# One queue or two for the expert weights: w2 loads moved from GpSimd's queue to SyncE's

**Trace summary.** One profiled execution on the slowest core, in us unless ns is written; L12 is line 12 of the kernel. 1 busy time (PEld: TensorE's weight loads), 2 busy tenths in 40 slices (PEclk: granted clock), 3 DMA queues, 4 the chain that ended last, 5 costly groups with the idle time before them and its releaser, 6 DMA issues.

```text
span 1617.8 us, 19110 instructions
## 1 busy us (share of the span) xinstructions
PE 1478.1 (91%) x8210; PEld 1081.7 (67%) x8210; DVE 501.7 (31%) x875; ACT 194.6 (12%) x317; POOL 79.3 (5%) x81
## 2 busy tenths in 40 slices
PE   5999999999999899988988977999999999999985
PEld 4888888888888798978864437645454545455441
DVE  7220038057225542423453035111202020212204
ACT  0000222013010321222000000100011010101000
POOL 0000000000000030312000000000000000000000
PEclk9999999999999796979889995999999999999998
DMA  9441444344341000000026820688796969697881
GB/s 300 156 156 52 126 135 152 109 156 156 110 150 53 0 1 1 1 0 1 1 104 245 354 83 1 259 335 343 310 383 269 429 269 424 272 392 305 354 341 65
DMA packets 90491, 297.43 MB, mean 184 GB/s; under 512 B 4704, under 2 KB 70496, under 8 KB 70976
## 3 DMA queue, kind: packets, MB, share of 16 engines
q1 hardware_dynamic: 81728, 229.46, 37.4%
q0 software_dynamic: 8704, 67.11, 10.4%
HBM read 294.46 MB, written 2.10 MB: 183 GB/s over the span
## 4 chain that ended last, share of the span: by engine, by line
PE 86%; DVE 8%; issue 2%; DMA 2%; ACT 1%; DVEq 0%; SPq 0%; ACTq 0%; PEldq 0%
PE bank L422 20%; PE bank L816 13%; PE bank L794 7%; PE bank L866 7%; PE bank L723 6%; PE bank L415 5%; PE bank L853 4%; PE bank L437 3%; PE bank L621 3%; PE bank L629 2%; PE bank L628 2%; PE bank L806 2%; DMA mem<-w 1%; PE bank L673 1%; PE bank L453 1%
## 5 line engine op out<-in xcount | busy, mean ns | idle before, releaser
L422 PE MATMUL bank<-mem 128*128 128x256 f32 x1664 | 361.1, 379 | 0.0
L422 PEld LDWEIGHTS bank<-mem 128*128 128x128 f32 x1664 | 315.7, 190 | 44.0 <-issue 1.4
L816 PE MATMUL bank<-mem 128*32 128x512 f32 x512 | 227.6, 598 | 2.3 <-DVE mem L1523 2.3
L816 PEld LDWEIGHTS bank<-mem 128*32 128x32 f32 x512 | 54.0, 110 | 150.8 <-issue 144.9
L794 PE MATMUL bank<-mem 128*32 128x256 f32 x2048 | 118.9, 381 | 17.3 <-DVE mem L1545 9.3
L794 PEld LDWEIGHTS bank<-mem 128*32 128x32 f32 x2048 | 86.3, 109 | 59.0 <-issue 38.6
L866 PE MATMUL bank<-mem 128*128 (+1 forms) x512 | 119.0, 389 | 1.9 <-DVEq L1555 1.9
L723 PE MATMUL bank<-mem 128*128 128x512 f32 x256 | 114.5, 610 | 4.2 <-DMA mem<-w_out 4.2
L866 PEld LDWEIGHTS bank<-mem 128*128 128x128 f32 x512 | 114.0, 311 | 2.0 <-DVEq L1555 2.0
L1523 DVE TENSOR_TENSOR mem<-mem,bank 128x64 f32<-128x64 f32 x32 | 7.1, 221 | 325.8 <-ACT mem L1073 325.8
L723 PEld LDWEIGHTS bank<-mem 128*128 128x128 f32 x256 | 50.1, 197 | 67.4 <-issue 67.4
(11 more groups left out here) (287 smaller groups left out, 1384.8 us busy)
## 6 DMA issues: line engine op xcount, KB each, us to landing
mem<-w SPq DMA_DIRECT2D x64, 2048.0 KB, 13.4
mem<-w_in SPq DMA_DIRECT2D x32, 2048.0 KB, 8.8
mem<-w POOLq DMA_DIRECT2D x32, 2048.0 KB, 10.1
mem<-w_out SPq DMA_DIRECT2D x16, 1024.0 KB, 9.0
mem<-x SPq DMA_DIRECT2D x2, 1024.0 KB, 6.1
mem<-x SPq DMA_DIRECT2D x1, 2048.0 KB, 11.5
out<-mem SPq DMA_DIRECT2D x2, 1024.0 KB, 4.0
mem<-lora SPq DMA_DIRECT2D x1, 1536.0 KB, 13.3
```

What stands on the lines that cost most here:

```text
L422: last = mm(bank[b][:, c * T:(c + 1) * T], RING[b][:, k, c * P:(c + 1) * P], HT[:, k, :], start=(k == 0), stop=(k == K - 1), skip_group_ch ...
L816: last = mm(bank[3 + n][32 * b:32 * b + 32, :], HD[s][:, f, :], WD[s][:, f, n * 512:(n + 1) * 512], start=(f == 0), stop=(f == 1), skip_gr ...
```

**Old kernel.**

- median of 3 runs: 1621.75 us (1619.52 to 1622.92)
- profiled execution, own time: 1619.52 us
- its span: 1617.8 us
- TensorE matmul busy (PE): 1478.1 us, 91%
- VectorE / ScalarE / GpSimd busy: 501.7 / 194.6 / 79.3 us
- hardware DMA queue (SyncE's): 229.46 MB, 37.4% of 16 engines' span
- software DMA queue (GpSimd's): 67.11 MB, 10.4%
- chain that ended last: PE 86%, DVE 8%, issue 2%, DMA 2%, ACT 1%

**Reference program.**

```python
def _hier_moe(x, group_w, group_b, expert_w, expert_b, w1, w3, w2):
    ...
    hid = jax.nn.silu(jnp.einsum('td,edf->tef', xt, w1)) * jnp.einsum('td,edf->tef', xt, w3)
    y = jnp.einsum('tef,efd->td', hid * gates[..., None], w2)
```

**Modification.** All loads of w2 go from GpSimd's program into SyncE's. In the loop over later experts SyncE now waits for `wu_free`, issues w1 and w3 of an expert, waits for `wd_free`, issues w2 of the same expert, and only then turns to the next expert. The first two loads of w2 move too: that of expert 1 stands behind the w_out row 13, that of expert 0 behind the last w_out row. GpSimd's loop and the semaphore `wd_go` go.

```diff
-        pg_mixed, wd_go = sem("pg_mixed"), sem("wd_go")
+        pg_mixed = sem("pg_mixed")
...
+            def load_down(e, s):
+                sp.dma_start(WD[s].unsqueeze(1), w2v[:, e, :, :]).then_inc(wd_in[s], 16)
+
             for k in range(K):
...
                 elif k == 10:
                     load_up(slice(1, 2), 1)
+                elif k == 13:
+                    load_down(slice(1, 2), 1)
                 elif k == 14:
                     sp.dma_start(RWT, router.rearrange("(p k) n -> p k n", k=K)).then_inc(rw_in, 16)
+            sp.wait_ge(wo_tile, 2)
+            load_down(slice(0, 1), 0)
+
             def later_experts(r):
 
                 def load(b, use, e):
                     s = b % 2
                     sp.wait_ge(wu_free[s], use)
                     load_up(e, s)
+                    sp.wait_ge(wd_free[s], use)
+                    load_down(e, s)
...
                     for b in range(2):
                         sp.wait_ge(wu_free[b], r * 16)
                         load_up(slice(b, b + 1), b)
+                        sp.wait_ge(wd_free[b], r * 16)
+                        load_down(slice(b, b + 1), b)
                     later_experts(r)
...
-            def load_down(e, s):
-                pool.dma_start(WD[s].unsqueeze(1), w2v[:, e, :, :]).then_inc(wd_in[s], 16)
-
-            def later_experts(r):
-
-                def load(b, use, e):
-                    pool.wait_ge(wd_free[b % 2], use)
-                    pool.sem_inc(wd_go, 1)
-                    load_down(e, b % 2)
...
-            pool.wait_ge(wo_mm, 11)
-            load_down(slice(1, 2), 1)
-            pool.wait_ge(wo_tile, 2)
-            load_down(slice(0, 1), 0)
-            later_experts(0)
...
```

**Forecast.** TensorE was taken to bound the expert stage; 1.9 + 14.5 + 0.7 = 17.1 us against a gap of 16.4 gave 0.7 to 0.8 us per round, 6 us over eight. Forecast 1628 us, range 1619 to 1640.

**After the run.** Slower: a run takes 0.88% more time than it did.

| | before | changed |
|---|---|---|
| median | 1621.78 us | 1636.82 us |
| ratio | 1 | 1.0088, 95% interval 1.0063 to 1.0112 |
| span of the profiled execution | 1617.8 us | 1630.1 us |
| first up product to the end of the span | 1617.8 - 1021.51 = 596.3 us | 1630.1 - 1014.48 = 615.6 us |

The change costs 14 us (0.88%; 10 to 18 us by the interval). One execution of the changed kernel, 1797.35 us at a mean granted clock of 0.81 against 0.94 in the others, counts in the median but not in the ratio. The difference of the two spans, 12.3 us, isn't that cost: the stages ahead of the experts, whose products are the same, ended 7.0 us earlier in this execution of the changed kernel. The last line of the table is the fairer comparison of two traces: 19.3 us more in the expert stage.

The account below looks back on a forecast made before the run.

Parts of the forecast that it names:

- Nothing to gain: Expert stage: up products waited only 0.6 us for transfers, 2 times in 2048, so the change removes almost nothing from TensorE's path.
- A stall at the fourth up product in every round: Fourth expert's w1 and w3, requested after the first down product and behind w2, land late: 0.7 to 0.8 us each round.
- The size of a stall in the loop: Ahead of each fourth up product: 17.1 us needed against a gap of 16.4 us, a stall of 0.7 to 0.8 us.
- 1.9 us until bytes flow: Start of the late loads: bytes flowed 1.9 us after the first up product ended, taken for the late request too.
- 14.5 us of transfer: Three loads ahead of the fourth up product: 6.29 MB at the hardware queue's 433 GB/s take 14.5 us.
- 0.7 us behind the last byte: End of the late loads: some 0.7 us more after the last byte, from an issue landing after 7.4 us.
- Eight equal rounds: Expert stage: the stall of 0.7 to 0.8 us occurs in each of eight rounds, giving 6 us.
- The costly side of the range: Opposite miss, at the fourth up products: a lower transfer rate makes each stall 2 us and the time 1638 us.
- a case of 400 GB/s: Three transfers in a row at 400 GB/s instead of 433: each stall 2 us, time 1638 us; no chance of its own.

**Why the prediction had the right cause and less than half of the cost.**

**What the loss is.** It is the order of the requests in SyncE's program. In the changed kernel w1 and w3 of each round's fourth expert are asked for only after the round's first down product, and behind the 2 MiB of w2. TensorE reached the fourth up product 16.4 us after that down product before the change, and the 6.29 MB land after 17.8 us; in the last round, which has no gathers between its products, it got there after 13.3 us, and they land after 18.7 us. With the same single queue but the requests in the order in which TensorE frees the buffers the kernel took 1620.79 us, ratio 1.0002 (0.9989 to 1.0016), and no up product waited for a transfer; with the two queues of before and only the wait added it took 1632.49 us, ratio 1.0081. So the shared queue by itself costs nothing that these runs can tell (at most 0.16%, 2.6 us); in the traces it only makes the stalls behind a late request longer (15.9 and 17.1 us of waiting in two traces with one queue, 9.2 us with two).

**Nothing to gain: right.** The forecast said that the path could gain almost nothing, since up products waited only 0.6 us for transfers. With the order put right, moving w2 to SyncE's queue moved the time by 0.02% (-0.11 to 0.16%).

**A stall at the fourth up product in every round: right in place and cause.** The forecast said that w1 and w3 of the fourth expert, asked for behind the first down product and behind w2, land just too late. The trace shows eight waits for weights, 17.1 us in all, each ahead of the fourth up product. When w1 and w3 were asked for ahead of w2, behind the same wait, 0.8 us of waiting was left and the time was 1622.7 us.

**The size of a stall in the loop: too small.** The forecast added 1.9 us until bytes flow, 14.5 us of transfer and 0.7 us behind the last byte, 17.1 us against a gap of 16.4, and so a stall of 0.7 to 0.8 us. Measured in one round: 17.8 us, of which by estimate 1.5, 15.2 and 1.1 us. The transfer was the term sized too small: it was taken at 433 GB/s, the rate of a slice in full flow, but the stream started slower, with 315 GB/s in the 2 us from 1266 us, and averaged 414. In a second trace of the changed kernel the loop's seven idle times were 1.43 to 1.70 us, 1.52 us in the mean, 1.2 us above the 0.3 us that lies there anyway. A sum that comes out within a few per cent of its gap carries its errors over whole: 0.7 us in 17 doubled the stall of that round.

The Trainium skill, "DMA: Bandwidth & Descriptors", section "Anatomy of one DMA — SWDGE (gpsimd) path", fits, for one load from GpSimd's queue, 2.0 us plus the bytes at 436 GB/s; an estimate from it for 6.29 MB, which three loads from SyncE's queue carry here, is 16.4 us. From the first of the three requests (1264.39 us) to the product that needs them (1282.09 us) the trace has 17.7 us; the measurement decides. The same page, section "Issuing engines are not separate DMA queues", says that transfers from different engines run on the same 16 DMA engines and interleave. The runs agree: with the requests in the order in which the buffers come free the time is the same with one queue or two (ratio 1.0002), and with the late requests both stall.

**Eight equal rounds: wrong, and the larger miss.** The forecast multiplied the loop's stall by eight, 6 us in all. The last round is peeled from the loop and gathers nothing for a next one, so its gap is 13.3 us, not 16.4. It waits 5.2 to 5.8 us, and TensorE's clock falls in that idle time: in one trace the granted clock was 1.00 until 1578 us, 0.50 (1.2 GHz) from there, and the product behind the stall took 5.78 us instead of 3.71. With the last two experts alone in the changed order the kernel took 1630.25 us against 1621.45 us before: 8.8 us by the medians (6 to 12 us by the interval), where the forecast had 0.7 to 0.8. The other seven rounds together cost about as much: 6.4 us by the medians (from the changed kernel's 1636.61 us), 8.6 us by the waits in its trace. The rows that would have shown it, the last round's timeline, were in the trace of before; both of the two waits for weights counted there lay in that round, ahead of the up products at 1557.48 and 1570.48 us.

The sum with the measured terms, from that second trace: 8.6 us in seven rounds (10.7 - 2.1), 4.9 us of the last stall (5.21 - 0.3) and 2.3 us of the slow product (6.01 - 3.71) make 15.8 us; the change measured 15.2 us in the runs beside it. Of the 9.8 us that the forecast lacked, the last round makes 6.5 us and the other seven 3.3 us.

**The costly side of the range: near in time, partly by luck.** The forecast also named a case of 400 GB/s for three transfers in a row, a stall of 2 us in every round and 1638 us. The measured 1636.82 us lies beside it, but came about otherwise: at 414 GB/s, with 1.2 us in each of seven rounds and 7.2 us in the last. The range of 1619 to 1640 us was wide enough for a slower stream; the last round was in no term of it.

**What to carry to other kernels.**

One instruction stream that issues loads for several buffers should issue them in the order in which the buffers come free. A wait out of that order holds back every request behind it, however idle the DMA queue is (20 GB/s here while SyncE waited), and costs time once the bytes behind it no longer fit the gap that is left: 6.29 MB did not, 4.19 MB all but did (1622.7 us). Check it by writing the consumer's order of frees beside the issuer's order of waits, and for every request that moves later compare bytes and latency with the gap that is left. Do it for a round that is peeled from the loop on its own: here the last round's gap was 13.3 us, the loop's 16.4.

**What was not expected of the hardware.**

The stages ahead of the experts, the same products in every kernel here, ended at different times: the first up product started at 1014.3 us in the trace of the kernel with one queue and the requests in the order of the frees, and at 1023.3 us in that of the changed kernel with only its last two experts put in that order. Stretches of those two traces well ahead of the change, with the granted clock as the number ahead of the last two:

```profile
600.00:680.00 80.00, 76.22 (x559) 72.43 (x559) 33.24 (x49) 15.77 (x30) 20.80 (x17) 0.87 0.00 1
```

```profile
600.00:680.00 80.00, 77.17 (x505) 71.92 (x504) 30.92 (x45) 14.21 (x28) 17.08 (x15) 0.77 0.00 1
```

TensorE was granted 0.87 in the one and 0.77 in the other. Ahead of these stretches the two traces stood 0.3 us apart (the same product started at 568.87 and at 568.61 us), so the clock there fits the 9 us; that it makes all of them is not shown. These 9 us are more than half of what the change costs, so single spans can't be subtracted here. The stage that the change touches can be compared more closely, but it too varied, 615.6 and 612.3 us in two traces of the changed kernel. And the longer stalls were followed by slow products: in the changed kernel's first trace 3.73 us after 1.78 us of idling, 5.25 us after 2.75 us (granted clock 0.59 and 0.56 in the two stretches of 2 us from 1052 us), 5.78 us after 5.70 us (0.50).
